# The first gather of the expert rounds as single-pass products of split rows, with the norm's factor applied after the projection

### What does this kernel compute?

```python
def rms_norm(x, g):
    y = x * lax.rsqrt(jnp.mean(x * x, axis=-1, keepdims=True) + EPS)
    return y * g

def moe_swiglu(h, router, w_gate, w_up, w_down):      # h = rms_norm(x, od_norm_ffn)
    t = h.reshape(b * s, d)                           # 256 x 1024
    logits = t @ router                               # 8 experts
    top_val, top_idx = lax.top_k(logits, 2)
    top_w = softmax(top_val)
    gates = sum(one_hot(top_idx, 8) * top_w[..., None], axis=1)
    for e in range(8):                                # w_gate, w_up: 1024 x 3584, w_down: 3584 x 1024
        out += gates[:, e:e+1] * ((silu(t @ w_gate[e]) * (t @ w_up[e])) @ w_down[e])
    return out
```

### What was edited?

Round 0 takes the rows of `x` split in two (`x_hi`, `x_lo`, both fp32r) and a matrix of zeros and ones (`pickr`, fp32r, the one that the fetch of rows uses already). Each product of before becomes two. The rstd of each slot is made by one more product, copied to `slot_rstd`, and applied as the scale of silu's argument and as a factor of the product with up; after round 0 it is set to 1, since the rows of later rounds hold it already.

```diff
+        x_hi = at("x_hi", [P, TC, D], A_QK, F32R)
+        x_lo = at("x_lo", [P, TC, D], A_QK + 2048, F32R)
...
             def gather_first():
-                pe.wait_ge(place_pick, 2)
+                pe.wait_ge(pick_ready, 2)
+                pe.wait_ge(x_hi_ready, 3)
+                pe.wait_ge(x_lo_ready, 3)
                 for b in range(2):
                     for k in range(4 * b, 4 * b + 4):
+                        out, cols = B[4 + b][:, (k % 4) * P:(k % 4 + 1) * P], slice(k * P, (k + 1) * P)
                         for c in range(TC):
-                            last = mm(B[4 + b][:, (k % 4) * P:(k % 4 + 1) * P], x[:, c, k * P:(k + 1) * P], pick[:, c, :], start=(c == 0), stop=(c == TC - 1))
+                            mm(out, x_hi[:, c, cols], pickr[:, c, :], start=(c == 0), stop=False)
+                            last = mm(out, x_lo[:, c, cols], pickr[:, c, :], start=False, stop=(c == TC - 1))
                     last.then_inc(turned_ready, 1)
+
+            def rstd_by_slot():
+                for c in range(TC):
+                    last = mm(B[7][:, 2:3], pickr[:, c, :].bitcast(F32), rstd[:, 3, c:c + 1], start=(c == 0), stop=(c == TC - 1))
+                last.then_inc(slot_rstd_made, 1)
...
             gather_first()
             slot_rows(0)
+            rstd_by_slot()
# ScalarE
+            A(x_hi[:, 0, :], x[:, 0, :], ACT.Copy).then_inc(x_hi_ready, 1)
             square(3, 0)
+            for half in range(2):
+                act.wait_ge(x_ready, 11 + half)
+                A(x_hi[:, 1, half * 512:(half + 1) * 512], x[:, 1, half * 512:(half + 1) * 512], ACT.Copy).then_inc(x_hi_ready, 1)
             square(3, 1)
...
-                            A(sg[:, j % 2, :], B[2 + 2 * (j % 2)][:, :], ACT.Silu).then_inc(sg_ready_m, 1)
+                            if j == 0:
+                                act.wait_ge(slot_rstd_ready, rnd + 1)
+                            A(sg[:, j % 2, :], B[2 + 2 * (j % 2)][:, :], ACT.Silu, scale=slot_rstd[:, 0:1]).then_inc(sg_ready_m, 1)
# VectorE
-            for c in range(TC):
-                add_residual(3, U_DENSE, c)
+            add_residual(3, U_DENSE, 0)
+            dve.wait_ge(x_hi_ready, 1)
+            V.tensor_tensor(x_lo[:, 0, :], x[:, 0, :], x_hi[:, 0, :].bitcast(F32), ALU.subtract).then_inc(x_lo_ready, 1)
+            add_residual(3, U_DENSE, 1)
             # (the copies to hT stand here)
+            for half in range(2):
+                dve.wait_ge(x_hi_ready, 2 + half)
+                V.tensor_tensor(x_lo[:, 1, half * 512:(half + 1) * 512], x[:, 1, half * 512:(half + 1) * 512],
+                                x_hi[:, 1, half * 512:(half + 1) * 512].bitcast(F32), ALU.subtract).then_inc(x_lo_ready, 1)
...
-                V.tensor_scalar(pick[:, c, :], C("slot"), slot_of[:, 0, c:c + 1], rstd[:, 3, c:c + 1], ALU.is_equal, ALU.mult).then_inc(place_pick, 1)
+                V.tensor_scalar(pickr[:, c, :], C("slot"), slot_of[:, 0, c:c + 1], None, ALU.is_equal).then_inc(pick_ready, 1)
...
             packed_out(0, 0)
+            dve.wait_ge(turned_ready, 2)
             split_to(U_DENSE + 1)
             packed_out(0, 1)
             split_to(U_DENSE + 2)
+            dve.wait_ge(slot_rstd_made, 1)
+            V.tensor_copy(slot_rstd[:, :], B[7][:, 2:3]).then_inc(slot_rstd_ready, 1)
             rows_out(0, True)
...
-                            V.tensor_tensor(hid[:, j % 2, :], sg[:, j % 2, :], B[3 + 2 * (j % 2)][:, :], ALU.mult).then_inc(hid_ready_m, 1)
+                            V.scalar_tensor_tensor(hid[:, j % 2, :], B[3 + 2 * (j % 2)][:, :], slot_rstd[:, 0:1], sg[:, j % 2, :], ALU.mult, ALU.mult).then_inc(hid_ready_m, 1)
+                            if j == JB - 1 and not final:
+                                dve.wait_ge(hid_ready_m, rnd * JB + JB)
+                                V.memset(slot_rstd[:, :], 1.0).then_inc(slot_rstd_ready, 1)
```

More of the change, by code:

```diff
@@ L247, in build @@
         router = sb(ctx, "router", [P, KD, NE])
+        slot_rstd = sb(ctx, "slot_rstd", [P, 1])
         tick = sb(ctx, "tick", [P, 1])
@@ L388, in build @@
         gvar_ready, gstd_ready, vn_ready, wsT_ready, mixed_done, sg_made, sg_hi_ready, sg_ready = (sem("gvar_ready"), sem("gstd_ready"), sem("vn_ready"), sem("wsT_ready"), sem("mixed_done"), sem("sg_made"), sem("sg_hi_ready"), sem("sg_ready"))
+        x_hi_ready, x_lo_ready, slot_rstd_made, slot_rstd_ready = sem("x_hi_ready"), sem("x_lo_ready"), sem("slot_rstd_made"), sem("slot_rstd_ready")
         router_ready, turned_act, turned_dve = sem("router_ready"), sem("turned_act"), sem("turned_dve")
@@ L1091, in expert @@
                     if j == 1 and final:
-                        pe.wait_ge(place_pick, 4)
+                        pe.wait_ge(place_pick, 2)
                         for c in range(TC):
@@ L1708, in picks, with pick_rows @@
                     V.tensor_scalar(pickr[:, c, :], C("slot"), slot_of[:, bass.ds(rnd, 1), c], None, ALU.is_equal).then_inc(pick_ready, 1)
+                pick_rows(rnd)
+            def pick_rows(rnd):
                 V.tensor_scalar(sel[:, :, 1:2], row_of[:, bass.ds(rnd, 1), :].rearrange("p r c -> p c r"), 1.0, None, ALU.add).then_inc(pick_ready, 1)
@@ L1731, in _ @@
             for c in range(TC):
-                V.tensor_scalar(pick[:, c, :], C("slot"), slot_of[:, 0, c:c + 1], rstd[:, 3, c:c + 1], ALU.is_equal, ALU.mult).then_inc(place_pick, 1)
+                V.tensor_scalar(pickr[:, c, :], C("slot"), slot_of[:, 0, c:c + 1], None, ALU.is_equal).then_inc(pick_ready, 1)
             chain(V.scalar_tensor_tensor(row_of[:, 0:NE, :].rearrange("p r c -> p c r"), second[:, :, :], float(SEQ),
                                          C("tok").unsqueeze(2).broadcast_to([P, TC, NE]), ALU.mult, ALU.add))
-            picks(0)
+            pick_rows(0)
             dve.wait_ge(pos_done, 2)
```

### What did one profiled run look like?

The page is one execution under the profiler, slowest core; times in us unless marked ns, Lnnn a source line. Parts: engine busy times, 40 slices in busy tenths (PEclk is TensorE's granted clock), DMA queues, the critical chain, the costliest instruction groups (busy, mean ns, idle before and its releaser), DMA issues.

```text
span 1360.8 us, 18574 instructions
## 1 busy us (share of the span) xinstructions
PE 1334.4 (98%) x6806; PEld 1133.2 (83%) x6806; DVE 1092.9 (80%) x879; ACT 929.0 (68%) x833; POOL 63.7 (5%) x73
## 2 busy tenths in 40 slices
PE   7999999999999999999999999999999999999997
PEld 6779999979878888888888888888888888888886
DVE  5555555677569889888988988898898889889897
ACT  6554333364657777778777777777777777777775
POOL 0000100000121000000000000000000000001000
PEclk9999999999989999999999999999999999999999
DMA  9337665543359999999999999999999999999993
GB/s 359 121 104 255 241 213 186 186 154 125 103 193 379 395 396 381 390 383 360 397 389 378 363 383 386 360 397 389 377 365 392 388 353 396 373 393 367 394 395 121
DMA packets 193514, 431.33 MB, mean 317 GB/s; under 512 B 7104, under 2 KB 36928, under 8 KB 193344
## 3 DMA queue, kind: packets, MB, share of 16 engines
q1 hardware_dynamic: 189840, 417.65, 83.4%
q0 software_dynamic: 3632, 13.11, 2.4%
HBM read 422.34 MB, written 8.39 MB: 317 GB/s over the span
## 4 chain that ended last, share of the span: by engine, by line
PE 95%; DVE 2%; ACT 1%; DMA 0%; issue 0%; SPq 0%; DVEq 0%; ACTq 0%
PE bank L1029 15%; PE bank L1036 15%; PE bank L1032 15%; PE bank L1060 7%; PE bank L1065 7%; PE bank L1070 7%; PE bank L705 4%; PE bank L711 4%; PE bank L708 4%; PE bank L727 2%; PE bank L733 2%; PE bank L721 2%; PE bank L1078 2%; DVE dw_lo L1407 1%; PE bank L690 1%; PE bank L797 1%
## 5 line engine op out<-in xcount | busy, mean ns | idle before, releaser
L1773 DVE TENSOR_TENSOR wlo<-raw,whi 128x2048 fp32r<-128x2048 f32 x286 | 653.0, 2290 | 84.3 <-ACT whi L1343 82.4
L1343 ACT ACTIVATE whi<-raw 128x2048 fp32r<-128x2048 f32 x286 | 548.0, 1919 | 137.7 <-PE bank L1036 73.2
L1029 PE MATMUL bank<-whi,xe_hi 128*128 128x512 f32 x896 | 244.8, 395 | 0.0
L1036 PE MATMUL bank<-whi,xe_lo 128*128 128x512 f32 x896 | 240.2, 390 | 0.0
L1032 PE MATMUL bank<-wlo,xe_hi 128*128 128x512 f32 x896 | 240.0, 390 | 0.0
L1032 PEld LDWEIGHTS bank<-wlo,xe_hi 128*128 128x128 f32 x896 | 168.2, 188 | 35.7 <-DVE wlo L1773 0.2
L1036 PEld LDWEIGHTS bank<-whi,xe_lo 128*128 128x128 f32 x896 | 168.2, 188 | 35.4
L1029 PEld LDWEIGHTS bank<-whi,xe_hi 128*128 128x128 f32 x896 | 164.6, 188 | 31.6
L1060 PE MATMUL bank<-whi,ht_hi 128*128 128x512 f32 x444 | 121.1, 395 | 0.0
L1065 PE MATMUL bank<-wlo,ht_hi 128*128 128x512 f32 x444 | 118.8, 390 | 0.0
L1070 PE MATMUL bank<-whi,ht_lo 128*128 128x512 f32 x444 | 118.8, 390 | 0.0
(11 more groups left out here) (327 smaller groups left out, 1277.5 us busy)
## 6 DMA issues: line engine op xcount, KB each, us to landing
raw<-in_od_moe_w_up SPq DMA_DIRECT2D x104, 1024.0 KB, 8.0
raw<-in_od_moe_w_down SPq DMA_DIRECT2D x96, 1024.0 KB, 7.5
raw<-in_od_moe_w_gate SPq DMA_DIRECT2D x88, 1024.0 KB, 7.6
raw_more<-in_od_moe_w_gate SPq DMA_DIRECT2D x24, 1024.0 KB, 7.6
raw_more<-in_od_moe_w_down SPq DMA_DIRECT2D x16, 1024.0 KB, 8.1
raw<-in_ev_ffn_w_gate SPq DMA_DIRECT2D x11, 1024.0 KB, 5.2
raw<-in_ev_ffn_w_up SPq DMA_DIRECT2D x11, 1024.0 KB, 5.6
raw<-in_ev_ffn_w_down SPq DMA_DIRECT2D x11, 1024.0 KB, 4.9
```

The lines of the kernel that those rows point to most:

```text
L1029: mm(bank[:, :], xe_hi[:, 4 * half + k, :], hi[:, k * 512:(k + 1) * 512], start=half + k == 0, stop=False)
L1036: last = mm(bank[:, :], xe_lo[:, 4 * half + k, :], hi[:, k * 512:(k + 1) * 512], start=False, stop=4 * half + k == KD - 1)
L1343: A(whi[:, n % SPLIT, :], raw_of(U_DENSE + n), ACT.Copy).then_inc(hi_ready, 1)
L1773: V.tensor_tensor(wlo[:, n % SPLIT, :], raw_of(U_DENSE + n), whi[:, n % SPLIT, :].bitcast(F32), ALU.subtract).then_inc(lo_ready, 1)
```

### How long did it take before?

| | value |
|---|---|
| median of 3 runs | 1362.43 us |
| the profiled execution | 1362.6 us |
| its span | 1360.8 us |
| PE busy | 1334.4 us (98%) |
| DVE busy | 1092.9 us (80%) |
| ACT busy | 929.0 us (68%) |
| the chain that ended last | PE 95%, DVE 2%, ACT 1% |
| mean granted TensorE clock | 0.995 |

### What did the forecast say?

TensorE was taken to bound the time from the gather on: 3.7 us for the gather plus 0.2 us for the rstd product, 3.9 us, less up to 0.3 us of hidden stall, predicting 1366.0 us, range 1362.3 to 1367.2.

### What happened to the run time?

Run time stayed within half a per cent, up by 0.27%.

| | before | after |
|---|---|---|
| median | 1362.43 us | 1366.94 us |
| runs | 5, 1362.27 to 1363.77 us | 5, 1366.18 to 1370.41 us |
| ratio | | 1.0027, 95% interval 1.0016 to 1.0039 |
| profiled execution | 1362.6 us | 1366.52 us |
| its span | 1360.8 us | 1364.7 us |

What follows compares the result with a forecast made beforehand.

Steps and rivals of the forecast that it cites:

- The step that failed first: In round 0's gather: products double from 32 to 64, 43 remain at full clock, 4.9 us, end 3.7 us later.
- The step that failed second: In the gather: TensorE's clock rises from 0.50 near 399.2 us, as before, with 21 products done by then.
- the pace of these short products: In the gather: loading 128x128 weights sets it, whatever columns or passes; 0.21 us at half clock, 0.115 at full.
- the rival, in which the pace follows the columns: In the gather: 0.057 us per product (0.113 at half clock), gather end unmoved, 1362.6 us; within 0.2% had chance 0.33.
- the splits of the rows: Before the gather: copies to x_hi and x_lo fall mostly into waits of ScalarE (5.14 us) and VectorE (6.99 us).
- the product for the slot's rstd: On TensorE's path in round 0: adds two fp32 loads, 0.24 us.

### Why was the prediction right in its time and wrong in its main step?

- **The main cause of the slowdown is TensorE's granted clock.** It stood at 0.50 (1.2 GHz) from about 389.4 to 406.5 us, 17.1 us in place of 6.8. The single-pass products of 128 columns did not bring it back while they ran, though TensorE was busy in every moment from 395.2 to 402.1 us. With the gather alone put back to fp32 and everything else of the change kept, the clock was back at about 400.2 us and the kernel took 1363.65 us against 1363.35 before. With 24 of the 32 single-pass products streaming 256 columns in place of 128, it was back at about 398.4 us and the kernel took 1363.53 against 1363.3. The change as made took 1366.94 against 1362.43. The kernel before takes as long in some executions (five of 41, 1366.4 to 1366.7 us, at a mean clock of 0.991 to 0.993 against 0.993 to 0.996 in the others); with the single-pass gather of 128 columns 16 of 22 took 1366.2 us or more. So the change made usual what was rare; where the clock came back in the rare ones was not traced.
- **What the Trainium skill says beside it.** The Trainium skill's page "TensorE: Matmul & The Clock Gate", section "Part 1: The HAM clock gate (the "warmup" mystery)", says that "the default state is throttled, and activity releases the throttle". That the clock came back 4.5 us into the fp32 gather of the kernel before agrees with it. Activity in that sentence cannot be read as the busy time of a profile: TensorE showed 6.90 of 6.90 us busy in the new gather and the clock stayed at 0.50.
- **The step that failed first: the gather goes from 32 to 64 products, so that 43 are left at full clock, 4.9 us, and it ends 3.7 us later.** The loops hold 16 fp32 products before, each with two records in the trace, and 32 single-pass products after, with one record each. The prediction took the 32 records of before for 32 products and doubled them; the trace after has 32 again. The gather took 7.02 us against 6.00, 1.02 us more and not 3.7.
- **The step that failed second: the clock rises near 399.2 us, as before.** It rose at 406.5. That it might depend on which products run was not considered. The two errors offset each other, by luck. An estimate with the right count and the clock back at 399.2 us: in the 4.0 us from the gather's start at 395.2, at 0.213 us each, about 19 products are done, the other 13 take 13 x 0.115 = 1.5 us, and the end is 400.7, so no change but for the rstd product. The late clock then added what the wrong count had put in: of the 4.3 us by which the chain of work that ended last grew, 1.02 lie in the gather, 1.47 in the first eight expert products, 0.85 in the rstd product, 0.20 in the fetch of rows, 0.76 in the router's products. The number was right and its reason was not.
- **Right: the pace of these short products does not follow their columns or passes.** At half clock it is 0.21 us for a record of an fp32 product, for a single-pass product of 128 columns and for one of 256; at full clock 0.11 to 0.12 (for the single-pass products this is read from the kernel with the widened gather). So the rival, in which the pace follows the columns, failed. That the weight load sets the pace was inferred and not isolated.
- **Passes.** The Trainium skill's page "FP8 and Floating Point Precision", section "TensorE Precision Notes", says that true FP32 takes four passes through the array. No run here shows the passes one by one. As an estimate from that page, a record of the old gather would hold two passes of 128 columns, as many columns as the widened single-pass product streams. The two have the same pace, 0.21 us at half clock, and both kernels had the clock back in the gather, which is consistent with it.
- **Right: the splits of the rows lie in waits of ScalarE and VectorE.** Added alone to the kernel before they gave 1363.0 us against 1363.35, ratio 0.9998.
- **Mis-sized: the product for the slot's rstd, forecast at 0.24 us.** It is two fp32 products, so four records, and took 0.85 us on the chain at half clock; with the gather in fp32 again, and so at full clock, it took 0.45, so 0.40 of the 0.85 are the clock's. Left out alone, the kernel still took 1366.59 us against 1363.35.
- **Not foreseen and still open: the clock's fall.** It came at 389.4 rather than 392.5 us, inside the router's products, which took 2.70 in place of 1.94 us. TensorE's instructions ahead of it are the same in both. In the traces of this study it fell between 389.4 and 390.0 in four (the change, fp32 gather with the rest of the change, rstd product left out, wide products ahead of the gather) and between 391.6 and 392.5 in three (before, before with the splits, widened gather). The widened gather differs from the change only behind that point, so the edits do not explain it. Why it falls at one or the other stays open; in the trace after it cost 0.76 us in the router's products.

### What carries over to other kernels?

Count how many records a product becomes in the trace before comparing it with its replacement: a single-pass product of up to 256 columns with a fresh weight load was no faster here (0.21 us at half clock) than one of the two records of an fp32 product. In a narrow stage that follows a wait, read the granted clock along with the durations: here single-pass products of 128 columns in place of fp32 ones left the clock at 0.50 and charged the next stage 1.47 us. Where the pace of short products doesn't come from their columns, try wider ones; here 256 columns cost nothing and the clock came back. Look at the spread of single executions too: a time that the change makes usual may be one that the kernel before shows now and then.

### What did the runs show of the hardware that was not expected?

- A useless second copy of 128 columns in 24 of the 32 products made the kernel faster: ratio to the kernel before 1.0005 with it and 1.0027 without.
- A busy share of 100% over 6.9 us at 128 columns per weight load left the clock at 0.50; 2.9 us of 512-column products ahead of such a gather did not change that.
- After the narrow gather, expert products of 512 columns ran at half clock from 403.3 us until it rose at 406.5; that alone cost 0.89 + 0.58 = 1.47 us.
- Executions of one kernel differ by some 5 us, and the long ones have the lower mean clock: in 41 executions the kernel before took 1361.4 us (at 0.996) to 1366.7 us (at 0.993).
